# A recurrent state built from single heads' rounded sums and remainders side by side, read half a unit later, with the last mean on VectorE

## The edit

The parts of a weight unit now lie in one buffer, rounded part and remainder side by side. The transposed sum is stored by head: for an even head its rounded part and then its remainder, for an odd head the remainder and then the rounded part. `first_state` does one 128 x 256 matmul for each head and block of 128 rows (32 in all) where there were 48 of the same size; its product holds hi x hi, hi x lo, lo x hi and an unused lo x lo. ScalarE copies the two lo x hi parts out, VectorE copies the hi x lo parts and adds hi x hi, and then adds both; the first chunk's decay moves into the chain of the four chunk states. The order of weight units on ScalarE and VectorE changes around it, `state_reads` for both tiles stands behind the first piece of unit 1 of the output projection, and the last piece's sum of squares is made by one VectorE instruction in place of a ScalarE square and a VectorE mean.

```diff
--- before.py
+++ after.py
@@ -137,8 +137,8 @@
         lead = alloc("lead", [P, KT + 2 * HALF])
         n1 = lead[:, 0:KT]
         stage = [lead[:, KT:KT + 2 * HALF]] + [alloc(f"stage{i}", [P, 2 * HALF]) for i in range(1, STAGE)]
-        w_hi = [alloc(f"w_hi{i}", [P, 2 * HALF], F32R) for i in range(RING)]
-        w_lo = [alloc(f"w_lo{i}", [P, 2 * HALF], F32R) for i in range(RING)]
+        w_both = [alloc(f"w_both{i}", [P, 2, 2 * HALF], F32R) for i in range(RING)]
+        w_hi, w_lo = ([v[:, i, :] for v in w_both] for i in range(2))
         wkg_hi = alloc("wkg_hi", [P, KT * KG], F32R)
         wkg_lo = alloc("wkg_lo", [P, KT * KG], F32R)
         for i in range(WIDE - RING):
@@ -209,6 +209,7 @@
         n2b = xt_in[:, 1, :]
         at_hi, at_lo = (v[:].rearrange("p s n -> p (s n)") for v in (xt_hi, xt_lo))
         n2 = xo[:, 0:2 * OWN * D].rearrange("p (k s n) -> p k s n", k=KT, s=2)
+        at_half = [v.rearrange("p (a b n) -> p a b n", b=4, n=DK) for v in (at_hi, at_lo)]
         a_hi, a_lo = at_hi, at_lo
         ms2 = probs[:, 0, 0:6 * OWN].rearrange("p (a t i) -> p a t i", a=2, t=OWN)
         g_sum, g_act, u_sum = ga, gb, pt[:, 0:HALF]
@@ -315,7 +316,7 @@
                          slice(j * KG, (j + 1) * KG), k0 + j) for j in range(cols // KG)]
             s = slot_of(g, i)
             if not step:
-                return [(w_hi[s][:], w_lo[s][:], slice(0, cols), None)]
+                return [(w_hi[s], w_lo[s], slice(0, cols), None)]
             return [(w_hi[s][:, j * step:(j + 1) * step], w_lo[s][:, j * step:(j + 1) * step],
                      slice(j * step, (j + 1) * step), k0 + j) for j in range(cols // step)]
 
@@ -1049,14 +1050,21 @@
                 if k % 2 == 1:
                     ins.then_inc(at_ready, 1)
 
+        def at_block(i, blocks):
+
+            a = 4 * (i % 2)
+            return at_half[i // 2][:, a:a + 4, blocks, :]
+
+        def sums_of(i):
+            return bank[:, B_SUM + i, :].rearrange("p (a b n) -> p a b n", b=2, n=DK)
+
         def at_split_hi(act, i):
             act.wait_ge(at_ready, i + 1)
-            nc.scalar.activation(at_hi[:, i * HALF:(i + 1) * HALF], bank[:, B_SUM + i, :], ACT.Copy).then_inc(at_hi_ready, 1)
+            nc.scalar.activation(at_block(i, slice(0, 4, 3)), sums_of(i), ACT.Copy).then_inc(at_hi_ready, 1)
 
         def at_split_lo(dve, i):
-            c = slice(i * HALF, (i + 1) * HALF)
             dve.wait_ge(at_hi_ready, i + 1)
-            nc.vector.tensor_tensor(at_lo[:, c], bank[:, B_SUM + i, :], at_hi[:, c].bitcast(F32),
+            nc.vector.tensor_tensor(at_block(i, slice(1, 3)), sums_of(i), at_block(i, slice(0, 4, 3)).bitcast(F32),
                                     ALU.subtract).then_inc(at_lo_ready, 1)
 
         def first_state(pe, i):
@@ -1064,14 +1072,18 @@
             pe.wait_ge(at_lo_ready, i + 1)
             if i == 0:
                 pe.wait_ge(gg_out, OWN)
-            hi, lo = unit_ready(pe, "gv", i)
+            unit_ready(pe, "gv", i)
+            both = w_both[slot_of("gv", i)]
+            at = (at_hi, at_lo)[i // 2]
             for p in range(2):
                 for j in range(2):
-                    k = 2 * i + j
-                    a = slice(k * GK + p * P, k * GK + (p + 1) * P)
-                    v = slice(j * HALF + p * 2 * DV, j * HALF + (p + 1) * 2 * DV)
-                    ins = three_pass(bank[:, B_S0 + p, 0:2 * DV], at_hi[:, a], at_lo[:, a], hi[:, v], lo[:, v],
-                                     k == 0, k == KT - 1)
+                    for side in range(2):
+                        a = 4 * DK * (4 * (i % 2) + 2 * j + p) + 2 * DK * side
+                        v = j * HALF + (2 * p + side) * DV
+                        first = i == 0 and j == 0 and p == 0
+                        ins = nc.tensor.matmul(bank[:, B_S0 + side, p * 2 * DV:(p + 1) * 2 * DV], at[:, a:a + 2 * DK],
+                                               both[:, :, v:v + DV], start=first, stop=i == 3 and j == 1,
+                                               skip_group_check=True)
             ins.then_inc(unit_used, 1)
 
         def gv_scale(eng, t):
@@ -1099,40 +1111,44 @@
                                            start=True, stop=True)
             ins.then_inc(u_ready, 1)
 
+        def state_parts(side, rows, part):
+
+            v = bank[rows * DK:(rows + 1) * DK, B_S0 + side, :].rearrange("p (a b v) -> p a b v", a=2, b=2)
+            return v[:, :, part, :]
+
         def first_state_out(act):
 
             act.wait_ge(*released[("gv", 3)])
-            act.wait_ge(own_exp, 2)
-            for p in range(2):
-                for j in range(2):
-                    r, g = slice(j * DK, (j + 1) * DK), 2 * p
-                    ins = nc.scalar.activation(state[r, 0, p, :], bank[r, B_S0 + p, j * DV:(j + 1) * DV], ACT.Copy,
-                                               scale=chunk_g[r, g:g + 1])
-            ins.then_inc(s0_out, 1)
+            for side in range(2):
+                nc.scalar.activation(state[side * DK:(side + 1) * DK, 1, :, :], state_parts(side, 1 - side, 0),
+                                     ACT.Copy).then_inc(s0_out, 1)
 
         def states(dve):
 
+            dve.wait_ge(*released[("gv", 3)])
+            for side in range(2):
+                nc.vector.tensor_copy(state[side * DK:(side + 1) * DK, 0, :, :], state_parts(side, side, 1)).then_inc(state_ready, 1)
+            for side in range(2):
+                v = state[side * DK:(side + 1) * DK, 0, :, :]
+                dve.wait_ge(state_ready, side + 1)
+                nc.vector.tensor_tensor(v, state_parts(side, side, 0), v, ALU.add).then_inc(state_ready, 1)
+            dve.wait_ge(s0_out, 2)
+            dve.wait_ge(state_ready, 4)
+            nc.vector.tensor_tensor(state[:, 0, :, :], state[:, 0, :, :], state[:, 1, :, :], ALU.add).then_inc(state_ready, 1)
             dve.wait_ge(u_ready, 1)
-            dve.wait_ge(s0_out, 1)
+            dve.wait_ge(own_exp, 2)
             for c in range(CHUNKS):
                 t, i = divmod(c, 2)
-                if c > 0:
-                    dve.wait_ge(state_ready, 2 * c)
+                dve.wait_ge(state_ready, 5 + 2 * c)
                 for p in range(2):
                     update = bank[:, B_U + i, t * 2 * DV + p * DV:t * 2 * DV + (p + 1) * DV]
-                    g = t * 4 + p * 2 + i
-                    if c == 0:
-                        ins = nc.vector.tensor_tensor(state[:, c, p, :], update, state[:, c, p, :], ALU.add)
-                    else:
-                        ins = nc.vector.scalar_tensor_tensor(out=state[:, c, p, :], in0=state[:, c - 1, p, :],
-                                                             scalar=chunk_g[:, g:g + 1], in1=update, op0=ALU.mult,
-                                                             op1=ALU.add)
-                    ins.then_inc(state_ready, 1)
+                    g = p * 2 if c == 0 else t * 4 + p * 2 + i
+                    nc.vector.scalar_tensor_tensor(out=state[:, c, p, :], in0=state[:, max(c - 1, 0), p, :],
+                                                   scalar=chunk_g[:, g:g + 1], in1=update, op0=ALU.mult,
+                                                   op1=ALU.add).then_inc(state_ready, 1)
 
         def state_reads(pe, t):
-            pe.wait_ge(state_ready, 4 * t + 4)
-            if t == 0:
-                pe.wait_ge(s0_out, 1)
+            pe.wait_ge(state_ready, 5 + 4 * t + 4)
             for i in range(2):
                 c = 2 * t + i
                 for h in range(GH):
@@ -1477,6 +1493,15 @@
             nc.scalar.activation(junk[:, 0:c.stop - c.start], x_own[:, t, c], ACT.Square,
                                  accum_out=ss2[:, 1, t, p - 2 * t:p - 2 * t + 1]).then_inc(ss2_ready, 1)
 
+        def last_squares(dve):
+
+            t, c = PIECES[4]
+            dve.wait_ge(fin_added, 5)
+            dve.wait_ge(ms2_ready, 2 * OWN + 4)
+            nc.vector.tensor_tensor_reduce(out=hs[:, t, c], in0=x_own[:, t, c], in1=x_own[:, t, c], scale=1.0 / D,
+                                           scalar=ms2[:, 1, t, 1:2], op0=ALU.mult, op1=ALU.add,
+                                           accum_out=ms2[:, 1, t, 2:3]).then_inc(ss2_ready, 1)
+
         def final_mean(dve, p):
 
             t, i = PIECES[p][0], p - 2 * PIECES[p][0]
@@ -1489,7 +1514,9 @@
                                                in1=ms2[:, 1, t, i - 1:i], op0=ALU.mult, op1=ALU.add).then_inc(ms2_ready, 1)
 
         def final_rstd(pool, t):
-            pool.wait_ge(ms2_ready, 2 * OWN + (5 if t else 2))
+            pool.wait_ge(ms2_ready, 2 * OWN + (4 if t else 2))
+            if t == 1:
+                pool.wait_ge(ss2_ready, 2 * OWN + 5)
             last = slice(1 + t, 2 + t)
             nc.gpsimd.tensor_tensor(rs2[:, 1, t:t + 1], ms2[:, 1, t, last], neg_half[:, 0:1], ALU.pow).then_inc(rs2_ready, 1)
 
@@ -1717,12 +1744,12 @@
                 for i in range(4):
                     for t in range(OWN):
```

(40 more changed lines are left out.)

## The program it belongs to

```python
def rms_norm(x, w):
    y = xf * lax.rsqrt(jnp.mean(xf * xf, axis=-1, keepdims=True) + RMS_EPS)
    return (y * w.astype(jnp.float32)).astype(x.dtype)
...
def chunk_causal_gla(q, k, v, log_a, valid):
    kdec = kc * jnp.exp(total[:, :, None] - cum)
    U = jnp.einsum('bncht,bnchv->bnhtv', kdec, vc)
    G = jnp.exp(total)
    def step(S, inp):
        g, u = inp
        S = g[..., None] * S + u
        return S, S
    ...
    o = jnp.einsum('bncht,bnhtv->bnchv', qc, S_all)
...
def reference(...):
        hn = rms_norm(h, norm1_w[l])
        proj = hn @ w_in[l]
        sq, sk, sv, gq, gk, gv, gg, glr = jnp.split(proj, bounds, axis=-1)
        ...
        swa_out = swa_sink_attention(
            sq.reshape(B, L, SWA_Q_HEADS, SWA_HEAD_DIM),
            ...
        gla_o = chunk_causal_gla(
            ...
        gla_o = rms_norm(gla_o, gla_norm_w[l]).reshape(B, L, GLA_WIDTH).astype(hn.dtype)
        gla_out = gla_o * jax.nn.silu(gg)
        mix = jnp.concatenate([swa_out.astype(hn.dtype), gla_out], axis=-1) @ w_out[l]
        h = h + mix
        hn2 = rms_norm(h, norm2_w[l])
        h = h + (jax.nn.silu(hn2 @ w_gate[l]) * (hn2 @ w_up[l])) @ w_down[l]
    return rms_norm(h[:, META_PAD + N_META:], final_norm_w)
```

## Baseline

| | us |
|---|---|
| time, median of 3 runs (lowest to highest) | 400.79 (400.29 to 401.23) |
| the profiled execution's own time | 400.21 |
| its span on the slowest core, first to last instruction | 398.4 |
| spans of the 8 cores | 396.1 to 398.4 |
| TensorE (PE) busy | 388.6 (98%) |
| VectorE (DVE) busy | 280.4 (70%) |
| ScalarE (ACT) busy | 238.2 (60%) |
| GpSimd (POOL) busy | 38.8 (10%) |
| mean DMA rate | 174 GB/s |
| mean granted clock of TensorE, share of full speed | 0.995 to 0.998 |

### Its profile

How to read it: one execution, slowest core, us unless ns; L and a number is a source line. 1 busy time by engine, 2 the same in 40 slices (tenths; PEclk the granted TensorE clock), 3 DMA queues, 4 the chain that set the end, 5 groups by cost and what they waited for, 6 DMA issues and landing times.

```text
span 398.4 us, 6183 instructions; the slowest of 8 cores (396.1 to 398.4 us)
## 1 busy us (share of the span) xinstructions
PE 388.6 (98%) x2257; PEld 332.8 (84%) x2257; DVE 280.4 (70%) x449; ACT 238.2 (60%) x421; POOL 38.8 (10%) x54
## 2 busy tenths in 40 slices
PE   8989999999999999999999999999999999999994
PEld 4768988899899888898888888888888888888883
DVE  2779978878888856768867576666666666666644
ACT  4684499788877646757456555555555555555523
POOL 0055101223131200200200000000000000000001
PEclk9999999999999999999999999999999999999998
DMA  8984952594884065526635965555565655654002
GB/s 199 296 275 139 254 188 89 151 293 146 251 229 150 0 191 186 159 97 189 201 112 180 267 184 193 172 203 190 181 199 178 202 190 185 201 174 151 2 0 106
DMA packets 21517, 69.27 MB, mean 174 GB/s; under 512 B 2672, under 2 KB 3952, under 8 KB 21488
## 3 DMA queue, kind: packets, MB, share of 16 engines
q1 hardware_dynamic: 20752, 67.70, 54.9%
q10 hardware_dynamic: 736, 1.18, 1.2%
HBM read 67.83 MB, written 1.05 MB: 173 GB/s over the span
## 4 chain that ended last, share of the span: by engine, by line
PE 87%; DMA 3%; issue 3%; SPq 2%; DVE 2%; ACT 2%; POOL 0%; ACTq 0%
PE bank L373 19%; PE bank L374 18%; PE bank L375 18%; PE bank L1365 17%; PE bank L1370 9%; DMA stage<-in_w 3%; PE bank L770 1%; PE bank L778 1%; SPq L350 1%; SPq L530 1%; DVE w_lo L342 1%; PE bank L665 0%; PE bank L1289 0%; ACT w_hi L333 0%; PE bank L686 0%
## 5 line engine op out<-in xcount | busy, mean ns | idle before, releaser
L1365 PE MATMUL bank<-xo,w_hi 128*128 128x512 f32 x216 | 53.9, 392 | 0.1
L340 DVE TENSOR_TENSOR w_lo<-stage,w_hi 128x1024 fp32r<-128x1024 f32 x36 | 44.1, 1225 | 14.0 <-ACT w_hi L331 12.8
L373 PE MATMUL bank<-wkg_hi,xt_lo 128*128 128x272 f32 (+2 forms) x158 | 50.6, 320 | 0.0
L375 PE MATMUL bank<-wkg_hi,xt_hi 128*128 128x272 f32 (+2 forms) x158 | 49.9, 316 | 0.0
L374 PE MATMUL bank<-wkg_lo,xt_hi 128*128 128x272 f32 (+2 forms) x158 | 49.8, 315 | 0.0
L331 ACT ACTIVATE w_hi<-stage 128x1024 fp32r<-128x1024 f32 x36 | 38.0, 1057 | 17.4 <-PE bank L375 17.3
L340 DVE TENSOR_TENSOR wkg_lo<-stage,wkg_hi 128x1024 fp32r<-128x1024 f32 x26 | 32.8, 1263 | 18.6 <-ACT wkg_hi L331 18.6
L1365 PEld LDWEIGHTS bank<-xo,w_hi 128*128 128x128 f32 x216 | 39.4, 188 | 7.7 <-issue 0.3
L373 PE MATMUL bank<-w_hi,xo 128*128 128x512 f32 (+1 forms) x96 | 37.6, 392 | 2.2 <-DVE w_lo L342 1.8
L375 PE MATMUL bank<-w_hi,xo 128*128 128x512 f32 (+1 forms) x96 | 36.6, 382 | 0.0
L374 PE MATMUL bank<-w_lo,xo 128*128 128x512 f32 (+1 forms) x96 | 36.6, 381 | 0.0
(11 more groups left out here) (258 smaller groups left out, 858.4 us busy)
## 6 DMA issues: line engine op xcount, KB each, us to landing
stage<-in_w SPq DMA_DIRECT2D x70, 512.0 KB, 4.5
lead<-in_w SPq DMA_DIRECT2D x16, 512.0 KB, 4.5
xt_in<-in_xt SPq DMA_DIRECT2D x14, 512.0 KB, 5.6
stage<-in_x SPq DMA_DIRECT2D x9, 512.0 KB, 5.6
x_in<-in_x SPq DMA_DIRECT2D x6, 512.0 KB, 6.7
stage<-in_first_w SPq DMA_DIRECT2D x4, 256.0 KB, 8.7
x_own<-in_x SPq DMA_DIRECT2D x2, 512.0 KB, 6.9
stage<-in_w SPq DMA_DIRECT2D x2, 408.0 KB, 11.1
```

The costliest lines, as they stand in the source:

```text
L340: ins = nc.vector.tensor_tensor(lo, stage[STAGE_OF[n]][:, c], hi.bitcast(F32), ALU.subtract)
L373: nc.tensor.matmul(o, a_l, b_h, start=first, stop=False)
L375: return nc.tensor.matmul(o, a_h, b_h, start=False, stop=last)
L1365: nc.tensor.matmul(bank[:, b, :], hi[:, k * P:(k + 1) * P], n2[:, k, :, :].rearrange("p s n -> p (s n)"), start=k == 0, stop=False)
```

## On the chip

New time over old: 0.9963, so close to no change.

The changed kernel takes 399.14 us (median of 7 runs) where the kernel before takes 400.29 (median of 7, run beside it). The ratio is 0.9963, with a 95% interval of 0.9945 to 0.998: about 1.5 us faster, between 0.8 and 2.2. (Two of the seven runs of the changed kernel took 415 us, with two cores of one die at a lower clock; the ratio leaves them out, and the median without them is 398.87 us.)

The account below looks back on a forecast made before the run. The prediction took TensorE to bound the kernel where the change acts (98% busy, 87% of the chain of waits). It summed 1.9 - 0.8 + 0.25 = 1.35 us off 400.8 to 399.4 us, 8 times in 10 between 398.3 and 400.4.

Parts of the forecast that it names:

- TensorE's stage shrinks: Making of the first state: 16 of 48 matmuls dropped, 0.12 us each, so it ends 1.9 us sooner.
- some 0.8 us are given back: Ahead of the feed-forward layer: TensorE waits for the second norm and its remainder, losing 0.5 to 1.1 us of 1.9.
- five new passes: VectorE's added work over the state: two copies, two sums, one sum, each at least 0.31 us, some 1.9 us.
- the states are ready in time for the later reads: State reads by TensorE: they wait half a unit, so the states are ready in time.
- the one VectorE pass at the end: Last piece's square and mean: one 256-column pass of 0.4 to 0.5 us ends some 0.25 us sooner; the tail follows.
- the way to a slower kernel: Second norm: VectorE's longer list delays it past 203.78, TensorE waits some 2.5 us, time 401.2 us; chance of slower 0.06.

## Afterwards

### Why the prediction came out as it did

**The main cause.** The kernel is faster because TensorE does 16 matmuls of 128 x 256 less (32 for 48) in the making of the first state, a stage that TensorE bounded. The first state is done 1.93 us sooner. With 16 such matmuls put back into the changed kernel, the time is 1.001 of the kernel before and the gain is gone; with 16 left out of the kernel before (so that part of the state's product is missing) and nothing else changed, it is 0.9967, against 0.9963 for the whole change. By the traces the matmuls bring 1.93 us, VectorE's longer list takes 0.67 back, and the shorter end of the kernel adds 0.13.

**Where part of it went.** 0.67 of the 1.93 us are given back just ahead of the feed-forward layer, because VectorE reaches the second residual (the addition of the projection's second piece to the first tile's input, ahead of the second norm) too late. From the end of the first state to that residual TensorE's work takes 20.28 us (181.19 to 201.47 in the kernel before), VectorE's new list 21.00 (179.37 to 200.37). The difference is 0.72 us, and all but 0.05 of it becomes waiting on TensorE. With the first residual moved ahead of one weight unit's remainder, on VectorE alone, the feed-forward layer started 0.66 us sooner, 1.92 sooner than in the kernel before, and the time was 0.9942 of the kernel before (0.993 to 0.9954).

**Step by step.**

- *The prediction said that TensorE's stage shrinks by 16 x 0.12 = 1.9 us.* Measured: 1.93. The size of a matmul stayed the same and so did its pace, although its moving operand now comes from two places 4 KB apart. The Trainium skill, in "TensorE: Matmul & The Clock Gate", section "Back-to-back issue gap", gives 262 cycles between isolated matmuls of 256 columns at 2.4 GHz. From it 0.109 us a matmul is an estimate, and 1.75 us for the stage; in the trace, where each matmul has a weight load of its own, it is 0.12.
- *It said that some 0.8 us are given back, since VectorE gets to the second residual only 0.8 us sooner.* The place and the cause were right, and the sum nearly so (0.67), but the step to it was mis-sized: VectorE gets there 1.21 us sooner. With 0.8 sooner TensorE would have lost 1.1 us if it had no slack, and I took 0.5 to 1.1. The five new passes were taken too short (next point), so it is the rest of VectorE's list that was added up too long; the prediction gives no sum for it, and which term was too large stays open. The trace shows the whole of it: from the end of the first state VectorE's list is 1.80 us longer (21.00 for 19.20), of which 1.08 fill an idle stretch that VectorE had ahead of that residual.
- *It put VectorE's five new passes at some 1.9 us.* The two copies take 0.88 us, the two sums 0.88 and the last sum 0.43, with the gaps 2.45 us from the first copy to the first chunk's update (179.48 to 181.93). For the 256-column sum the Trainium skill, "VectorE: DVE Perf Modes", section "The TRN2 errata", gives (N + 151)/0.96 ns for a float32 sum of N columns, which makes 0.424 us an estimate; the trace has 0.43.
- *It said that the states are ready in time for the later reads.* They are: the last state is written at 184.46 us and TensorE, without a wait, starts to read at 184.80. With the reads half a unit earlier TensorE lost 0.61 us there and the feed-forward layer 0.27.
- *It said that the one VectorE pass at the end brings 0.25 us.* This term was mis-sized: it brings 0.13. The pass itself came out as forecast (0.4 to 0.5 us); what was missed is the start behind it. It takes 0.49 us where square and mean took 0.71, so it ends 0.21 us sooner after the addition, but GpSimd starts 0.15 us behind it where it started 0.08 behind the mean. Why that start is later, the runs don't show. The pass is two instructions in the trace, the main one and a read of the accumulator; so it stands in the Trainium skill, "VectorE: DVE Perf Modes", section "Two Vector instructions with no wait between them", and the trace agrees, with 0.48 and 0.08 us.
- *It named as the way to a slower kernel that the norm starts later than before and TensorE waits some 2.5 us.* That did not come: counted from the transposes of the sum, VectorE starts the norm at 31.72 us (202.67 - 170.95), where it was 32.94 (203.78 - 170.84).

The forecast was a gain of 1.35 us; the measured ratio makes it 1.5 us, with an interval from 0.8 to 2.2, and the sum of the trace is 1.36. That close match owes something to chance: the give-back was 0.13 too large and the tail 0.12 too large, and they cancel.

**What the prediction did not see.** The new state parts and the new orders are not hidden, however early or late TensorE is: with 16 matmuls put back, so that TensorE's work is as before, they cost 0.68 us ahead of the feed-forward layer. VectorE's list starts with the end of the first state and moves with it: from there to the second residual it is 21.00 us in the changed kernel and 21.00 with the 16 matmuls put back (180.92 to 201.92). All of the gain but the 0.13 us at the end is due to the matmuls. The later reads are no part of the 0.68, since with the reads half a unit earlier the feed-forward layer started 0.27 us later still. How the 0.68 is shared between the five passes and the orders is not shown.

### What to carry to other kernels

When matmuls are taken from the engine that bounds a stage, follow the freed time to the next point where that engine takes an operand from another: there compare the length of both lists from a common start. Here they were 20.28 us for TensorE and 21.00 for VectorE, and the difference is what was lost. A list that is too long need not be made shorter: look for its idle stretch (here VectorE's 0.79 us of waiting for ScalarE's squares) and put an independent instruction into it that stands ahead of the critical one, as the swap of the residual with a weight unit's remainder did.

### What the runs showed of the hardware

A moving operand in two runs of 128 columns, 4 KB apart, goes at the pace of one of 256 in a row: 8 matmuls start within 0.95 us (176.41 to 177.36), 0.12 each. The matmuls before, with one run of 256, start as far apart (174.08 and 174.20).

Behind a VectorE pass that also writes an accumulator, GpSimd starts 0.15 us after the end of the accumulator's read, in all four traces of kernels with that pass (392.39 to 392.54 in the changed kernel). Behind a plain one-column VectorE operation it is 0.08 us, in both traces of kernels without it (393.72 to 393.80 in the kernel before).
